# The front of the mixer: slabs of the input projection aligned with head groups, and heads rotated and normed on their PSUM bank

### What does this kernel compute?

```python
DEPTH, SEQ, D_MODEL, HEAD_DIM = 2, 256, 1024, 64

def mixer_sublayer(x, ...):
    hn = rms_norm(x, norm_g)
    proj = hn @ w_in                    # 1024 x 6728
    (qa, ka, va, qb, kb, vb, qi, ki, wi, q1, q2, k1, k2, vc, ga, gb, gc) = jnp.split(proj, ...)
    qa = norm_rope(qa, qk_gain[0], cos, sin)      # so too ka, qb, kb, q1, q2, k1, k2; 4 heads of 64 each
    o_a = moba_attention(qa, ka, va)
    qi = apply_rope(qi.reshape(b, s, 8, 64), cos, sin)          # no norm
    ki = apply_rope(rms_norm(ki, idx_k_gain), cos, sin)         # one head
    o_b = dsa_attention(qb, kb, vb, qi, ki, wi * 8 ** -0.5)
    o_c = diff_attention(q1, q2, k1, k2, vc, lam)
    o_c = rms_norm(o_c, diff_subln_gain) * (1.0 - lam_init)
    merged = sigmoid(ga) * (o_a @ w_proj_a) + sigmoid(gb) * (o_b @ w_proj_b) + sigmoid(gc) * (o_c @ w_proj_c)
    return x + merged @ w_out

def dsa_attention(q, k, v, q_idx, k_idx, w_idx):
    # logits = q_idx . k_idx * 64 ** -0.5 for 8 heads; score = sum over heads of w_idx * relu(logits),
    # causal; only the 64 keys of highest score take part in the softmax of each query

def reference(x, ...):
    for l in range(DEPTH):
        x = mixer_sublayer(x, ...)
        hn = rms_norm(x, norm_ffn[l])
        x = x + hier_moe(hn, ...)       # best of 4 groups, 2 of its 8 experts, SwiGLU with 512 hidden
    return x
```

### What was edited?

The input projection's columns are taken in another order and cut so that each group of heads is one slab: index queries, index key (72 columns, with the index weights), A heads, B heads, the values of A and B, the two groups of C heads, the values of C, then six slabs of gates. The first eight slabs alternate between bank pairs 0/1 and 2/3. Heads are not copied out: ScalarE writes their squares to SBUF, VectorE rotates on the bank and writes the normed heads from there; the token's `rstd` drops out of the heads' norm (`eps_ms` stands in for it) and goes into the index weights. The products of gains and rotation tables are made behind the norm, before the first rotation, without the set of ungained tables. All six groups are rotated, and both selections made, before the first mask of attention; in `ORDER` the first attention scores move from behind quarter 21 to behind quarter 32 of the new numbering. Two buffers (`qkT_c`, `probs_ab`) get places of their own in the space of `x_hi` and `x_lo`.

```diff
 
+HEADS_QI, HEADS_KI, VALUES_AB, VALUES_C, GATE0 = 0, 1, 4, 7, 8
+IN_SLABS = FULL + 1
+IN_COLS = [[(QI, W)], [(KI, HD + IDX_HEADS)], [(QA, W)], [(QB, W)], [(VA, W // 2), (VB, W // 2)], [(Q1, W)], [(K1, W)], [(VC, W)]]
+IN_COLS += [[(GATES + W * i, W)] for i in range(6)]
+IN_BANK = [0, 2, 0, 2, 0, 2, 0, 2] + 6 * [0]
+
+
+
 GROUPS = [
-    (QA, 2, 4, 0, 0, 0),
-    (QB, 2, 4, 2, 8, 2),
-    (QI, 1, 8, 7, None, 3),
-    (KI, 1, 1, 6, 16, 4),
+    (QI, 1, 8, None, None, 0),
+    (KI, 1, 1, 6, 16, 1),
+    (QA, 2, 4, 0, 0, 2),
+    (QB, 2, 4, 2, 8, 3),
     (Q1, 1, 8, 4, 17, 5),
     (K1, 1, 8, 5, 25, 6),
 ]
 NGROUPS = len(GROUPS)
-ROOTS = [0, 1, 3, 4]
+GROUP_AT = {group[5]: g for g, group in enumerate(GROUPS)}
+NROOTS = NGROUPS - 1
+EVACS = 2 * (IN_SLABS - NGROUPS)
+
+
+def evacuated(s):
+
+    return 2 * sum(1 for i in range(s) if i not in GROUP_AT)
+
+
 NSUM = 33
-NSETS = 8
-
-T_QA, T_KA, T_QB, T_KB, T_QI, T_KI, T_Q1, T_Q2, T_K1, T_K2 = 0, 2, 4, 6, 8, 12, 0, 2, 4, 6
+NSETS = 7
+
+T_QA, T_KA, T_QB, T_KB, T_QI, T_KI, T_Q1, T_Q2, T_K1, T_K2 = 0, 2, 4, 6, 8, 12, 13, 15, 17, 19
 T_CHUNKS = 13
 
-T_GROUP = [(0, 4), (4, 4), (8, 4), (12, 1), (0, 4), (4, 4)]
+T_GROUP = [(T_QI, 4), (T_KI, 1), (T_QA, 4), (T_QB, 4), (T_Q1, 4), (T_K1, 4)]
 
...
 def _order():
     steps = []
 
-    def piece(*chunks):
-        steps.extend(("quarter", 4 * s + 2 * half + i) for s, half in chunks for i in range(2))
+    def quarters(a, b):
+        steps.extend(("quarter", n) for n in range(a, b))
 
     def step(*names):
         steps.extend(names)
 
-    piece((0, 0), (0, 1), (1, 0))
-    step(("roots", 0))
-    piece((1, 1), (2, 0), (2, 1))
-    step(("turn", 0), ("roots", 1))
-    piece((3, 0), (3, 1))
+    quarters(0, 10)
+    step(("roots", 1), ("turn", 0))
+    quarters(10, 11)
     step(("turn", 1))
-    piece((4, 0), (4, 1))
-    step(("turn", 2), ("roots", 3))
-    piece((5, 0))
-    step(("turn", 3), ("scores", 0), ("scores", 1), ("scores", 2), ("scores", 3))
-    piece((5, 1))
-    step(("lambda",), ("scores", 4))
-    piece((6, 0))
+    quarters(11, 12)
+    step(("scores", 0))
+    quarters(12, 13)
+    step(("roots", 2))
+    quarters(13, 14)
+    step(("scores", 1))
+    quarters(14, 15)
+    step(("turn", 2))
+    quarters(15, 16)
+    step(("scores", 2))
+    quarters(16, 17)
+    step(("roots", 3))
+    quarters(17, 18)
+    step(("scores", 3))
+    quarters(18, 20)
+    step(("turn", 3))
+    quarters(20, 25)
+    step(("roots", 4))
+    quarters(25, 27)
+    step(("turn", 4))
+    quarters(27, 29)
+    step(("roots", 5), ("lambda",))
+    quarters(29, 31)
+    step(("turn", 5))
+    quarters(31, 33)
+    step(("scores", 4))
+    quarters(33, 34)
     step(("probs", 4), ("scores", 5), ("values", 4))
-    piece((6, 1), (7, 0))
+    quarters(34, 36)
     step(("probs", 5), ("scores", 6), ("values", 5))
-    piece((7, 1))
+    quarters(36, 38)
     step(("probs", 6), ("scores", 7), ("values", 6))
-    piece((8, 0))
-    step(("probs", 7), ("quarter", 34), ("values", 7), ("roots", 4), ("quarter", 35))
-    piece((9, 0))
-    step(("turn", 4))
-    piece((9, 1))
-    step(("turn", 5), ("quarter", 40), ("scores", 8), ("quarter", 41))
+    quarters(38, 40)
+    step(("probs", 7), ("scores", 8), ("values", 7))
+    quarters(40, 41)
     step(("scores", 9))
-    piece((10, 1))
+    quarters(41, 43)
     step(("probs", 9), ("scores", 10), ("values", 9))
-    piece((11, 0))
+    quarters(43, 44)
     step(("scores", 11))
-    piece((11, 1))
-    step(("quarter", 48), ("probs", 11), ("quarter", 49), ("values", 11))
-    piece((12, 1))
+    quarters(44, 47)
+    step(("probs", 11))
+    quarters(47, 48)
+    step(("values", 11))
+    quarters(48, 52)
     step(("heads",))
-    piece((13, 0), (13, 1))
+    quarters(52, 56)
     return steps
...
-        probT = [(gates[:, u % 2, 1024:2048] if u < 4 else qkv[:, u % 2, Q1:Q1 + 1024]).rearrange("q (k h t) -> q k h t", k=NT, h=NHEAD)
+        probT = [(probs_ab[:, u % 2, :] if u < 4 else qkv[:, u % 2, Q1:Q1 + 1024]).rearrange("q (k h t) -> q k h t", k=NT, h=NHEAD)
...
 
 
                     s, qc = n // 4, n % 4
-                    w = W if s < FULL else TAIL
+                    w = slab_width(s)
                     pe.wait_ge(lo_done, QUARTERS * L + n + 1)
                     for t in range(NT):
-                        if n == 0 and t == 0:
-
-                            pe.wait_ge(x_act, NT * L + 1)
                         if n in (0, 2):
 
                             pe.wait_ge(hT_ready, 4 * NORMS * L + n + t + 1)
                         if qc == 0:
 
-                            pe.wait_ge(in_evac, NT * ((FULL + 1) * L + s) + t + 1)
+                            before = max((i for i in range(s) if IN_BANK[i] == IN_BANK[s]), default=None)
+                            if before is None:
+                                pe.wait_ge(x_act, NT * L + s + 1)
+                            elif before in GROUP_AT:
+                                pe.wait_ge(heads_read, NGROUPS * NT * L + NT * GROUP_AT[before] + t + 1)
+                            else:
+                                pe.wait_ge(in_evac, EVACS * L + evacuated(before) + t + 1)
                         for c in range(2):
                             k = 2 * qc + c
-                            mm = parts(bank[t][:, 0:w], n, h_hi[:, k, P * t:P * t + P], h_lo[:, k, P * t:P * t + P],
+                            mm = parts(bank[IN_BANK[s] + t][:, 0:w], n, h_hi[:, k, P * t:P * t + P], h_lo[:, k, P * t:P * t + P],
                                        w * c, w, k == 0, k == KD - 1)
                         if t == 0 and qc == 3:
                             mm.then_inc(in_mm, 1)
...
-                    elif m == NIDX:
-                        pe.wait_ge(idx_added, NIDX * L + NIDX - 1)
+                    if 1 <= m <= NIDX:
+                        pe.wait_ge(idx_added, NIDX * L + m)
+                    if m == NIDX:
+                        pe.wait_ge(in_evac, EVACS * L + evacuated(VALUES_C + 1))
                     elif m > NIDX:
...
                 def chunk_out(s, t):
 
 
-                    w = W if s < FULL else TAIL
+                    if s == HEADS_QI:
+                        return
                     if t == 0:
-                        act.wait_ge(in_mm, (FULL + 1) * L + s + 1)
+                        act.wait_ge(in_mm, IN_SLABS * L + s + 1)
                     else:
                         act.wait_ge(quarter_mm, QUARTERS * L + 4 * s + 4)
-                    if (s, t) == (0, 0):
+                    src = bank[IN_BANK[s] + t]
+                    if s in GROUP_AT:
+                        _, sets, per, _, _, _ = GROUPS[GROUP_AT[s]]
+                        w = HD * sets * per
+                        nc.scalar.activation(xs_flat[:, t, W:W + w], src[:, 0:w], ACT.Square).then_inc(heads_squared, 1)
+                        return
+                    if (s, t) == (VALUES_AB, 0):
                         act.wait_ge(rstd_ready, NORMS * L + 1)
-                    src = bank[t]
-                    if (s, t) == (11, 0):
+                    if (s, t) == (GATE0, 0):
 
                         wait_apart(act, rotated, NGROUPS * (L + 1))
-                    if s < QKV:
-                        nc.scalar.activation(qkv[:, t, W * s:W * s + w], src[:, 0:w], ACT.Copy, scale=rstd[:, t:t + 1]).then_inc(in_evac, 1)
-                    elif s == QKV:
-
-                        v = GATES - QKV * W
-                        nc.scalar.activation(qkv[:, t, W * s:GATES], src[:, 0:v], ACT.Copy, scale=rstd[:, t:t + 1])
-                        nc.scalar.activation(gates[:, t, 0:W - v], src[:, v:W], ACT.Tanh, scale=half_rstd[:, t:t + 1]).then_inc(in_evac, 1)
+                    if s == VALUES_AB:
+
+                        nc.scalar.activation(qkv[:, t, 0:2 * QB].rearrange("q (g n) -> q g n", g=2)[:, :, VA:VA + W // 2],
+                                             src[:, :].rearrange("q (g n) -> q g n", g=2), ACT.Copy, scale=rstd[:, t:t + 1]).then_inc(in_evac, 1)
+                    elif s == VALUES_C:
+                        nc.scalar.activation(qkv[:, t, VC:VC + W], src[:, :], ACT.Copy, scale=rstd[:, t:t + 1]).then_inc(in_evac, 1)
                     else:
-                        nc.scalar.activation(gates[:, t, W * s - GATES:W * s - GATES + w], src[:, 0:w], ACT.Tanh, scale=half_rstd[:, t:t + 1]).then_inc(in_evac, 1)
+                        at = W * (s - GATE0)
+                        nc.scalar.activation(gates[:, t, at:at + W], src[:, :], ACT.Tanh, scale=half_rstd[:, t:t + 1]).then_inc(in_evac, 1)
 
                 def roots(g):
 
                     _, sets, per, _, h0, _ = GROUPS[g]
-                    nh = sets * per if g < 4 else NSUM - h0
-                    act.wait_ge(sums_ready, len(ROOTS) * L + ROOTS.index(g) + 1)
-                    nc.scalar.activation(hrt[:, :, h0:h0 + nh], hss[:, :, h0:h0 + nh], ACT.Sqrt,
-                                         bias=eps[:, 0:1], scale=1.0 / HD).then_inc(roots_ready, 1)
```

(197 more changed lines are left out.)

2 lines of the change are left out of this document (removed).

### What did one profiled run look like?

One profiled execution on the slowest core, in us unless ns is written; L12 is line 12 of the kernel. 1 busy time (PEld: TensorE's weight loads), 2 busy tenths in 40 slices (PEclk: granted clock), 3 DMA queues, 4 the chain that ended last, 5 costly groups with the idle time before them and its releaser, 6 DMA issues.

```text
span 1514.5 us, 18328 instructions
## 1 busy us (share of the span) xinstructions
PE 1378.2 (91%) x6608; PEld 796.9 (53%) x6608; DVE 550.6 (36%) x1118; ACT 420.6 (28%) x672; POOL 348.3 (23%) x152
## 2 busy tenths in 40 slices
PE   6878799989999999989867888999999999999997
PEld 5666678744444444434356666786444444443433
DVE  5976743431111211211169677444212112121111
ACT  5344464411111111111154444554111111111111
POOL 4844556500000000000057455574000000000000
PEclk9989999999999999999988899999999999999999
DMA  6433417869999999999934334289799999999995
GB/s 227 160 118 112 167 64 286 355 289 428 428 427 428 428 428 428 426 428 426 365 116 160 111 112 167 89 308 381 293 427 427 428 428 428 428 427 428 427 428 240
DMA packets 71277, 479.74 MB, mean 317 GB/s; under 512 B 11920, under 2 KB 12944, under 8 KB 46352
## 3 DMA queue, kind: packets, MB, share of 16 engines
q1 hardware_dynamic: 70464, 477.86, 77.1%
q10 hardware_dynamic: 720, 0.63, 0.1%
HBM read 477.42 MB, written 1.05 MB: 316 GB/s over the span
## 4 chain that ended last, share of the span: by engine, by line
PE 60%; DMA 16%; DVE 12%; DVEq 5%; issue 3%; ACT 3%; SPq 0%; ACTq 0%
PE bank L905 22%; DMA ring<-w_e_up 16%; PE bank L946 12%; PE bank L657 5%; PE bank L658 5%; PE bank L659 5%; PE bank L960 3%; DVE xs L1307 2%; PE bank L873 2%; DVEq L1311 1%; DVE xs L1309 1%; DVE qkv L1317 1%; PE bank L758 1%; PE bank L727 1%; DVE y_lo L1629 1%
## 5 line engine op out<-in xcount | busy, mean ns | idle before, releaser
L1197 POOL TENSOR_TENSOR w_lo<-ring,w_hi 128x1024 fp32r<-128x1024 f32 (+1 forms) x144 | 338.7, 2371 | 683.7 <-ACT w_hi L1025 683.2
L905 PE MATMUL bank<-ring,units 128*64 128x512 f32 x2048 | 459.7, 602 | 19.6 <-DMA ring<-w_e_up 14.3
L905 PEld LDWEIGHTS bank<-ring,units 128*64 128x64 f32 x2048 | 148.1, 138 | 281.9 <-issue 278.1
L946 PE MATMUL bank<-ring,qkv 128*64 128x512 f32 x1024 | 226.8, 594 | 4.1
L657 PE MATMUL bank<-w_hi,h_hi 128*128 128x512 f32 (+1 forms) x448 | 182.5, 407 | 8.4 <-ACT qkv L1068 6.7
L658 PE MATMUL bank<-w_lo,h_hi 128*128 128x512 f32 (+1 forms) x448 | 177.2, 395 | 0.0
L659 PE MATMUL bank<-w_hi,h_lo 128*128 128x512 f32 (+1 forms) x448 | 176.1, 393 | 0.0
L1025 ACT ACTIVATE w_hi<-ring 128x1024 fp32r<-128x1024 f32 (+1 forms) x144 | 143.2, 1013 | 69.0 <-PE bank L659 57.0
L946 PEld LDWEIGHTS bank<-ring,qkv 128*64 128x64 f32 x1024 | 84.7, 137 | 125.6 <-issue 125.6
L1174 ACT ACT_TABLE_LOAD x32 | 41.1, 1283 | 308.2 <-PE bank L905 308.2
L1629 DVE TENSOR_TENSOR y_lo<-bank,y_hi 128x512 fp32r<-128x512 f32 x64 | 44.3, 692 | 212.6 <-ACT y_hi L1180 179.6
(11 more groups left out here) (193 smaller groups left out, 1375.5 us busy)
## 6 DMA issues: line engine op xcount, KB each, us to landing
ring<-w_e_up SPq DMA_DIRECT2D x64, 2048.0 KB, 26.1
ring<-w_e_gate SPq DMA_DIRECT2D x64, 2048.0 KB, 25.9
ring<-w_e_down SPq DMA_DIRECT2D x62, 2048.0 KB, 25.3
ring<-w_in SPq DMA_DIRECT2D x26, 2048.0 KB, 8.0
ring<-w_out SPq DMA_DIRECT2D x4, 2048.0 KB, 9.9
ring<-w_proj_c SPq DMA_DIRECT2D x4, 1024.0 KB, 7.3
ring<-w_e_down SPq DMA_DIRECT2D x4, 1024.0 KB, 38.9
ring<-w_proj_a SPq DMA_DIRECT2D x4, 512.0 KB, 3.7
```

Source lines behind the costliest of these rows:

```text
L905: mm = nc.tensor.matmul(bank[4 + m][SLOTS * e:SLOTS * e + SLOTS, :], units[:, unit(q, u, c), SLOTS * e:SLOTS * e + SLOTS], slab(j, 2 * m + ...
L946: mm = nc.tensor.matmul(bank[7 - h][SLOTS * e:SLOTS * e + SLOTS, :], hidT[:, c, SLOTS * e:SLOTS * e + SLOTS], slab(j, 4 + e)[:, D * c + W ...
L1197: nc.gpsimd.tensor_tensor(w_lo[:, n % QBUFS, 0:w], ring[slot_of(n // 4)][:, w * (n % 4):w * (n % 4) + w], w_hi[:, n % QBUFS, 0:w].bitcast( ...
```

### What were the times without the change?

| what | value |
|---|---|
| time, median of 3 runs | 1510.58 us (1510.4 to 1511.36) |
| profiled execution: its own time | 1516.39 us |
| profiled execution: span | 1514.5 us |
| busy TensorE / VectorE / ScalarE / GpSimd | 91% / 36% / 28% / 23% |
| granted clock, profiled execution | 0.961 |
| weights, from the ring's queue | 477.86 MB |

### What happened to the run time?

The edit saved 2.3% of the run time.

The changed kernel takes 1476.05 us (median of 4 runs, 1475.14 to 1477.76) against 1510.97 us for the kernel before in the same job: a ratio of 0.9765, with a 95% interval of 0.9745 to 0.9785, or 34.9 us. The profiled execution has a span of 1474.5 us, 40.0 us under that of before, and a granted clock of 0.970 against 0.961. The profiled execution of the kernel before took 1516.39 us, 5.4 us above the median of its runs, and that of the kernel after 1476.32 us, 0.3 above: about 5 of the 40.0 us belong to that one execution and not to the change.

What follows compares the result with a forecast made beforehand. The first 240 us of each layer were taken as bound by TensorE and its stalls. 23 - 10 = 13 us net idle plus 7 us clock gave 20 us per layer, twice: 1510.6 - 40 = 1470 us, range 1448 to 1494.

Steps and rivals of the forecast that it cites:

- Idle time taken back at turns and slab ends: Per layer, 19.6 us of TensorE waiting at head transposes plus 3.4 us for ScalarE emptying a bank: 23 us recovered.
- A group of eight heads in about 9 us: VectorE's rotation chain: PSUM sources or targets make operations about 0.7 us each; the first group before ran 35.59 to 61.80.
- Idle time given back: New TensorE stalls per layer, from a held bank, selection before attention and delayed head transposes: 10 us off the 23 recovered.
- the slab behind the narrow one: Slab 2 of the input projection, held about 2 us by a group on its bank, since the preceding slab is short.
- late turns: Head transposes that come late in the changed kernel: 2 us more TensorE stall per layer.
- The second selection (of the 64 best keys), undivided before the first attention map: About 13 us selection and 4 us mask and exponential against 11 us given to TensorE: 6 us stall.
- The clock: Fewer TensorE stops raise the granted clock by some 0.04 of 170 us: 7 us per layer.
- The sum: Per layer, 13 us net idle saved and 7 us from faster clocking start the expert stage 20 us earlier, twice.
- The strongest way to the other side: Heads waiting in PSUM for ScalarE's roots and compressed attention maps stall TensorE 25 us more per layer: about 1520; slower 0.06.

### Why was the prediction right?

The forecast was 1470 us in a range of 1448 to 1494, with 0.91 for faster; the change took the kernel from 1510.97 to 1476.05 us. The main cause of the gain is the one it named: VectorE's rotations of the heads stood behind GpSimd's splits (its subtractions that make the low part of the weights), and TensorE stood behind the rotations. In the kernel before, half-width products with both sources in SBUF took 1292 ns and full-width ones 1689 ns in the mean; on the bank they take 418 and 700 ns. With only these operands moved to banks, and slabs, bank pair and order of steps left as before, the kernel took 1479.34 us, 32.0 of the 34.9 us. With the operands left in SBUF and GpSimd's splits cut to 64 columns, the same products took 443 and 706 ns. With only the turns (the transposes of the heads) and the attention steps moved later, the kernel before took 1526.75 us, and the whole change with the heads rotated from an SBUF copy 1543.02 us. So the new slabs, the second bank pair and the new order gain nothing that can be told apart: over the banks alone, the whole change has 3 us more, within what the runs leave uncertain.

The Trainium skill, in "SBUF — State Buffer", section "Who interferes with whom", says that a VectorE instruction with two SBUF inputs contends with a GpSimd instruction that reads SBUF; its section "Summary: rules for kernel authors" says that the second of the two to issue is blocked until the first finishes. The trace agrees. VectorE and GpSimd in the kernel before (start us, us):

```profile
83.99 0.69 DVE L1307 TENSOR_TENSOR xs<-qkv,gates 128x512 f32<-128x512 f32 x1
84.60 2.96 DVE L1309 TENSOR_TENSOR xs<-qkv,gates 128x256 f32<-128x256 f32 x2
87.63 2.73 DVE L1317 TENSOR_TENSOR qkv<-xs 128x512 f32<-128x512 f32 x1
...
84.45 2.49 POOL L1197 TENSOR_TENSOR w_lo<-ring,w_hi 128x1024 fp32r<-128x1024 f32 x1 [1.09 <-ACT w_hi L1025]
87.17 2.65 POOL L1197 TENSOR_TENSOR w_lo<-ring,w_hi 128x1024 fp32r<-128x1024 f32 x1 [0.23 <-ACT w_hi L1025]
```

The product at 83.99 begins before the split and takes 0.69 us; of the two half-width ones at 84.60, which take 2.96 us together, the first waits for its end; the sum at 87.63 begins behind the start of one and ends 0.54 us after it. Over the whole trace, the 23 full-width squares, products and sums that met no split took 0.68 to 0.69 us, and so did ten of the 11 that began ahead of a split or with it; the 22 that began well inside one took 2.40 to 2.89 us, and each ended about 0.55 us behind that split's end. The section on who interferes with whom says further that `tensor_reduce` never contends on this chip. The trace agrees with that too: in the kernel before, the four sums of squares by head that began inside a split took 0.68 or 0.69 us, the ten that met none 0.67 to 0.69.

Step by step:

- Idle time taken back at turns and slab ends: 23 us per layer were forecast. TensorE's wait for rotations was 39.0 us over both layers, and the profile after has none; its wait for ScalarE at slab ends was 7.9 us and is 3.9. That is about 21.5 us per layer. Right, in the main.
- A group of eight heads in about 9 us: it takes 7.7 us, from ScalarE's squares to the end of the norm, where the first group took 26.2 us before. Right. Two parts of the reasoning count for less than it gave them: with the banks alone, without the second pair and the later turns that were to hide a group, the wait for rotations was already down from 39.0 to 10.7 us; and a target in PSUM, which was counted like a source, did not help the norm in that run (978 ns in the mean, both sources in SBUF).
- Idle time given back, 10 us per layer: about 2 us at the slab behind the narrow one, 6 us before the first attention map, 2 us at late turns. The first did not come: TensorE was busy for all of the 40 us from 20 to 60 us. Late turns did not come either. The wait before the first map was 3.5 us. A wait that the forecast did not have came up: index scores that stand for VectorE's weighted sums, 4.1 us per layer where it was 1.6. Idle time fell from 31.1 and 30.9 us to 14.8 and 15.1 us, so 16 us per layer net, where 13 were forecast.
- The second selection (of the 64 best keys), undivided before the first attention map, holds up TensorE there: right, and over-sized. The scores of the first map were done at 127.48 us, VectorE ended the selection at 130.94 and began the mask at 131.25, and TensorE stood 3.5 us, not 6. With the two selections put back between the maps this stop is gone, but the kernel took 1491.0 us, 15 us more: TensorE stands 4.0 us at the second map's probabilities instead, and 6.3 us at its values, whose copied probabilities wait behind a selection. So the wait was real and its place the cheaper one of the two.
- The clock: a rise by 0.04, or 7 us per layer, was forecast, a size with no measured row behind it. The granted clock of the mixers rose from 0.92 and 0.92 to 0.93 and 0.95, and TensorE's busy time in them fell from 483.0 to 477.1 us, 3 us per layer at most (some of it can belong to the profiled execution of before, which was 5.4 us above the median of its runs). This is the term that was mis-sized most. Idle time was halved and not removed, and a stop still has its price behind it. In the kernel after, these are TensorE's products ahead of the wait at 130 us and behind it (start us, us):

```profile
129.81 0.39 PE L709 MATMUL bank<-w_lo,h_hi 128*128 128x512 f32 x1
...
133.94 1.11 PE L797 MATMUL bank<-square,qkv 128*128 128x128 f32 x4 [3.52 <-ACT qkv L1173]
...
139.29 0.63 PE L709 MATMUL bank<-w_lo,h_hi 128*128 128x512 f32 x1
...
143.02 0.40 PE L709 MATMUL bank<-w_lo,h_hi 128*128 128x512 f32 x1
```

The same product takes 0.39 us, then 0.63 us behind the wait, then 0.40 us again; the granted clock from 120 to 140 us was 0.82.

- The sum: 20 us per layer were forecast; the profiled mixers are 17 and 21 us shorter, the medians 34.9 us apart in all, 17.5 per layer. That it comes so near is in part luck: the idle time saved came out 3 us per layer larger than forecast and the clock's share 4 us smaller, and the two errors cancel. The strongest way to the other side, 25 us more of standing per layer from heads held on their banks and maps pressed together, did not come. A stall of that size does come when the rotations are slow: with the heads copied to SBUF, TensorE was idle 39.8 and 41.1 us in the two mixers (286 and 285 us long, busy 246.2 and 243.9), 25 and 26 us more than in the changed kernel. But it stood there at index scores (34.5 us over both layers) and at turns (21.3), and not at the attention maps.

### What carries over to other kernels?

Where VectorE shares a stage with a GpSimd stream that reads SBUF, compare the durations of one form of operation with each other: if the same shape takes 0.7 us here and 2.7 us there, give it one source in PSUM before moving anything else. A target in PSUM is not enough: with both sources in SBUF and the result in a bank, the norm still took up to 2.90 us. A later place in a fixed order of steps did not help here by itself: it moved the standing elsewhere, and cost 15 us. A wait that shows in the profile is no proof that the step behind it stands in the wrong place: the selections cost 3.5 us of standing per layer where they are, and 15 us more in all when put back between the maps. And a line of waits keeps its name when the wait moves to the next map: look up when it occurs before saying that it stayed.

### What did the runs show that was not expected?

- The new slabs, bank pair and order, with heads rotated from SBUF, made the kernel 32 us slower than the one before (1543.02 against 1511.38 us), although with the heads on their banks they do no harm. The run also has twelve more copies of ScalarE per layer; what they cost was not measured.
- With GpSimd's splits cut to 64 columns, busy GpSimd falls from 348.3 to 62.0 us and the kernel takes 1448.36 us, 28 us less than the changed one; TensorE's idle time is 6.3 and 7.2 us per mixer, 16 us less in all, and its busy time in the mixers 464.5 against 477.1 us. Some of it are collisions that VectorE has left (a sum from SBUF to SBUF in the second selection still takes 2.46 us at 128.48 in the changed kernel, just ahead of the first map's mask); how much was not told apart.
